# A chunked linear-attention mixer: V centred at its transposition, half-width level products, and a reordered last round

## What was changed

V's transposition becomes a product with `C_CENTER` (the unit matrix less the mean of each block of 64), so that the mean, its matmul and its subtraction go. The level products and `first` take only the columns that the masked copies keep: half the moving columns on TensorE, half the elements in the copies of ScalarE and VectorE, with strided reads and writes; the other half of `pp` is zeroed once. In round 0 and at the end of round 3 matmuls are added whose result nobody reads (`unused`: 20 in round 0, 16 in the state chain of round 3). Heads 4 and 5 are scored in round 3, and their maxima taken before the state chain; heads 6 and 7 come in between the steps of the last norm, and the first two output products before that norm's last scaling is through on VectorE. The scores move to the places of projections that are no longer read, so that the weight slots are free early: SyncE's first four loads wait for `r2` of round 3 and the further ones for no head. The first slot's split comes after head 4 on ScalarE and ahead of `lo5` on VectorE. The DMA for `memx` stands behind all heads in ScalarE's order.

```diff
-C_ID, C_ONES, C_BLK1, C_BLK64, C_ROPE, C_ROPEI, C_DUP, C_DUPR = range(8)
+C_ID, C_ONES, C_BLK1, C_CENTER, C_ROPE, C_ROPEI, C_DUP, C_DUPR = range(8)
...
-    const[:, C_BLK64] = same / CH
+    const[:, C_CENTER] = np.eye(P) - same / CH
...
-    OT = O1 + 20 * K
-    sm = [at(f"sm{j}", [P, 384], OT + 1536 * j) for j in range(8)]
+    dead = lambda t: e["O_P"] + (t * TW * 4 + 31) // 32 * 32
+    sm = [at(f"sm{j}", [P, 384], dead((T_K, T_R)[j // 4]) + 1536 * (j % 4)) for j in range(8)]
...
     def sync(sp):
         for g in lanes:
-            sp.wait_ge(YD.sems[g], RWKV_ALL)
+            CD.wait(sp, g, 3, "r2")
...
+    def half(x, lv, w):
+        return x.rearrange("p a (n k b) -> p a n k b", k=2, b=1 << lv)[:, :, :, w, :]
+    def half_of(x, lv, w):
+        return x.rearrange("p (n k b) -> p n k b", k=2, b=1 << lv)[:, :, w, :]
+    def packed(x, lv):
+        return x.rearrange("p (a n b) -> p a n b", a=4, b=1 << lv)
...
         def product(i, lv):
-                CA.done(act.activation(pp[g][:, :, :], ps[:, 4 * g, 0:T].rearrange("p (a b) -> p a b", a=4), ACT.Copy),
+                CA.done(act.activation(half(pp[g][:, :, :], lv, 0), packed(ps[:, 4 * g, 0:P], lv), ACT.Copy), g, f"c{lv}")
         def applied(i):
+            if i == 3:
+                exponentials(4)
         def variance(i):
-                YD.wait(act, g, i, "yc")
+                YD.wait(act, g, i, "yd")
                 YA.done(act.activation(yq[g][:, :], y1[g][:, :], ACT.Square), g, "yq")
+            if i == 3:
+                turned_copy(0)
+                turned_copy(1)
...
             applied(i)
+            if not more:
+                exponentials(5)
             preload(act, ACT.Sqrt)
...
-        turned_copy(0)
+        preload(act, ACT.Exp)
+        exponentials(6)
+        head(0)
+        turned_copy(2)
+        exponentials(7)
+        head(1)
         high(3)
-        turned_copy(1)
-        head(0)
+        for k in range(2, 8):
+            if k < 7:
+                turned_copy(k + 1)
+            head(k)
+            if k == 4:
+                split_first(0, 0)
         for g in lanes:
             act.wait_ge(YD.sems[g], RWKV_ALL)
         act.dma_start(e["memx"][:, :, :], A["memT"]).then_inc(e["mem_in"], 16)
-        preload(act, ACT.Exp)
-        for k in range(2, 9):
-            if k < 6:
-                exponentials(k + 2)
-            if k < 8:
-                turned_copy(k)
-            head(k - 1)
-            if k == 6:
-                split_first(0, 0)
...
                 for w, name in enumerate(("x0", "t0")):
-                    cd(i, g, name, dve.copy_predicated(xx[g][:, w, :, :].rearrange("p (h b) c -> p h b c", h=2),
+                    cd(i, g, name, dve.copy_predicated(xx[g][:, w, :, w:CH:2].rearrange("p (h b) c -> p h b c", h=2),
...
                     cd(i, g, f"z{lv}" if w and lv < 5 else f"x{lv}", dve.copy_predicated(
-                        xx[g][:, w, :, :], level(lv, w).to_broadcast([P, 4, CH]),
+                        half(xx[g][:, w, :, :], lv, w), level(lv, w).to_broadcast([P, 4, CH >> (lv + 1), 1 << lv]),
...
-        def mean(i):
+        def outputs(i):
                 yd_(i, g, "yd", dve.tensor_tensor(y1[g][:, CH:T], ps[:, 4 * g, CH:T], y1[g][:, CH:T], ALU.add))
-            for g in lanes:
-                YT.wait(dve, g, i, "mu")
-                yd_(i, g, "yc", dve.tensor_tensor(y1[g][:, :], y1[g][:, :], ps[:, 4 * g, 0:T], ALU.subtract))
+            if i == 3:
+                reciprocal(4)
+                reciprocal(5)
+                scaled(6)
...
         for g in lanes:
             masked(0, g)
+            dve.memset(pp[g][:, :, :], 0.0).then_inc(pre_d, 1)
...
+            else:
+                scaled(4)
+                scaled(5)
+                tops(4)
+                tops(5)
+                for k in range(4):
+                    reciprocal(k)
             state(i)
-            mean(i)
+            outputs(i)
...
             inverse(i)
             if more:
                 first(i + 1)
+            else:
+                tops(6)
             normed(i)
-        low_part(3)
         for k in range(8):
-            if k < 4:
-                maxima(k + 4)
-            if 1 <= k < 5:
-                reciprocal(k + 3)
-            if k == 6:
+            if k < 2:
+                reciprocal(k + 6)
+            if k == 1:
+                low_part(3)
+            if k == 5:
                 split_first(0, 0)
...
-                ins = pe.transpose(bank(i, g, "tv")[:, T + b * P:T + (b + 1) * P],
-                                   tiles(2 * i + g)[2][:, b * P:(b + 1) * P], ident[:, :])
+                ins = pe.matmul(bank(i, g, "tv")[:, T + b * P:T + (b + 1) * P],
+                                tiles(2 * i + g)[2][:, b * P:(b + 1) * P], blk[:, 1, :], start=True, stop=True)
...
+        def unused(bank, n):
+            for _ in range(n):
+                mm(ps[:, bank, 384:512], blk[:, 0, :], blk[:, 0, :], start=True, stop=True)
         def chunk_products(i):
+                    unused(0, 5)
         def first(i):
+                elif g:
+                    unused(5, 9)
-                    ins = mm(ps[rows(cc ^ turned), 4 * g + hd, o:o + CH], t_ if turned else n_, n_ if turned else t_,
+                    ins = mm(ps[rows(cc ^ turned), 4 * g + hd, o:o + CH // 2], t_ if turned else n_,
+                             n_[:, 1:CH:2] if turned else t_[:, 0:CH:2], start=True, stop=True)
         def applied_v(i):
+                if i == 0 and g:
+                    unused(3, 6)
         def product(i, lv):
-                        ins = mm(ps[rows(1 - cc), 4 * g, u * CH:(u + 1) * CH], lm[g][rows(cc), hd, b, 0:CH],
-                                 xx[g][rows(cc), 0, u, :], start=True, stop=True)
+                        ins = mm(ps[rows(1 - cc), 4 * g, u * HC:(u + 1) * HC], lm[g][rows(cc), hd, b, 0:CH],
+                                 half_of(xx[g][rows(cc), 0, u, :], lv, 0), start=True, stop=True)
         def doubled(i, lv):
-                        ins = mm(ps[f, 4 * g + 1, u * CH:(u + 1) * CH], pp[g][f, u, :], xx[g][f, 1, u, :], start=True, stop=True)
+                        ins = mm(ps[f, 4 * g + 1, u * HC:(u + 1) * HC], pp[g][f, u, :], half_of(xx[g][f, 1, u, :], lv, 1),
...
                 for g in lanes:
+                    if i == 3 and (c, g) != (1, 0):
+                        unused(2, 4)
                     CD.wait(pe, g, i, "n2" if c == 1 else "s2")
...
             for g in lanes:
+                if i == 3 and g == 0:
+                    unused(2, 4)
                 CD.wait(pe, g, i, "s3")
...
-        def mean(i):
-            for g in lanes:
-                YD.wait(pe, g, i, "yd")
-                YT.done(mm(ps[:, 4 * g, 0:T], blk[:, 1, :], y1[g][:, :], start=True, stop=True), g, "mu")
...
             if not more:
                 scores(2)
+                scores(4)
...
             if not more:
                 scores(3)
+                scores(5)
...
             else:
-                for k in range(4, 8):
-                    scores(k)
-            mean(i)
+                scores(6)
+                turned_p(0)
             if more:
                 chunk_products(i + 1)
             variance(i)
             if more:
                 first(i + 1)
+        scores(7)
+        turned_p(1)
         inverse(3)
-        turned_p(0)
         for k in range(8):
-            if k < 7:
+            if 1 <= k < 7:
                 turned_p(k + 1)
...
         mixer["sync"](sp)
         for r in range(RING):
             load(first + r, r)
-        sp.wait_ge(mixer["lo"], mixer["lo_all"])
...
         stream(first + 4, mlp.n0 + 4)
+        sp.wait_ge(mixer["lo"], mixer["lo_all"])
```

More of the change, by code:

```diff
@@ L173, in make_mixers @@
     m8 = at("m8", [P, 2, 8], e["O_HL"] + 9 * K + 640)
-    OT = O1 + 20 * K
-    sm = [at(f"sm{j}", [P, 384], OT + 1536 * j) for j in range(8)]
-    pt = [at(f"pt{j}", [P, 3, P], OT + 12 * K + 1536 * j) for j in range(2)]
-    sx_ = at("sx_", [P, 8, 4], OT + 15 * K)
+    dead = lambda t: e["O_P"] + (t * TW * 4 + 31) // 32 * 32
+    sm = [at(f"sm{j}", [P, 384], dead((T_K, T_R)[j // 4]) + 1536 * (j % 4)) for j in range(8)]
+    pt = [at(f"pt{j}", [P, 3, P], dead(T_V) + 1536 * j) for j in range(2)]
+    sx_ = at("sx_", [P, 8, 4], dead(T_V) + 3 * K)
     def steps(name, names, later=None):
@@ L212, in make_mixers @@
     softmax = lambda k: f"sm{k} ma{k} mb{k} ng{k} "
[L213 to L217, removed]
+    top = lambda k: f"ma{k} mb{k} ng{k} "
+    HD = Steps([sem("att_d")], "".join(softmax(k) for k in range(4)) + "sm4 sm5 " + top(4) + top(5) + "rc0 rc1 rc2 rc3 rc4 rc5 sm6 " +
+               top(6) + softmax(7) + "rc6 lo0 rc7 " + " ".join(f"lo{k}" for k in range(1, 8)))
+    HA = Steps([sem("att_a")], "".join(f"ea{k} eb{k} " for k in range(6)) + "pc0 pc1 ea6 eb6 h0 pc2 ea7 eb7 h1 " +
+               "".join(f"pc{k + 1} h{k} " for k in range(2, 7)) + "h7")
```

(31 more changed lines are left out.)

42 lines of the change are left out of this document (22 added, 20 removed).

## The computation

```python
def step(state, inp):
    r_t, w_t, k_t, v_t, kk_t, a_t = inp
    sa = jnp.einsum('bhvk,bhk->bhv', state, -kk_t)
    state = (state * w_t[:, :, None, :] + sa[..., None] * (kk_t * a_t)[:, :, None, :]
             + v_t[..., None] * k_t[:, :, None, :])
    return state, jnp.einsum('bhvk,bhk->bhv', state, r_t)
...
mean = jnp.mean(y, axis=-1, keepdims=True)
var = jnp.mean(jnp.square(y - mean), axis=-1, keepdims=True)
yn = ((y - mean) * lax.rsqrt(var + RWKV_LN_EPS)).reshape(B, S, RWKV_WIDTH)
...
h = h + jnp.concatenate([y_rwkv, y_att], axis=-1) @ w_mix_out[l]
```

## Baseline

| | us |
|---|---|
| median of 3 runs (lowest to highest) | 2660.44 (2657.66 to 2661.72) |
| profiled execution | 2660.84 |
| its span | 2659.1 |
| mean granted TensorE clock | 0.996 of full speed |
| round 0 of the mixer begins its `applied_v` | 296.06 |
| round 3 begins its `applied_v` | 405.61 |
| `mix_out` begins | 454.84 |

### Its profile

How to read it: one execution, slowest core, us unless ns; L and a number is a source line. 1 busy time by engine, 2 the same in 40 slices (tenths; PEclk the granted TensorE clock), 3 DMA queues, 4 the chain that set the end, 5 groups by cost and what they waited for, 6 DMA issues and landing times.

```text
span 2659.1 us, 45943 instructions
## 1 busy us (share of the span) xinstructions
PE 2622.8 (99%) x16858; PEld 2256.8 (85%) x16858; DVE 1943.4 (73%) x2965; ACT 1387.7 (52%) x2150; POOL 148.0 (6%) x162
## 2 busy tenths in 40 slices
PE   9999899999999999999999999999999999999998
PEld 8888787889888888888888888888888888888886
DVE  6778686777877877878887666578877756765675
ACT  6556565666544534435554454345455535553553
POOL 5600001301000000000000000000000000000000
PEclk9999999999999999999999999999999999999999
DMA  7555102555788888887778855677665655565554
GB/s 262 177 187 178 54 4 112 188 194 195 271 302 280 281 301 278 292 285 282 278 272 307 289 179 182 203 276 281 244 206 190 196 191 183 190 198 190 182 190 150
DMA packets 159503, 578.41 MB, mean 218 GB/s; under 512 B 18224, under 2 KB 18768, under 8 KB 158288
## 3 DMA queue, kind: packets, MB, share of 16 engines
q1 hardware_dynamic: 156368, 563.61, 61.3%
q10 hardware_dynamic: 1936, 9.44, 0.9%
q0 software_dynamic: 1008, 2.71, 0.4%
HBM read 572.81 MB, written 2.11 MB: 216 GB/s over the span
## 4 chain that ended last, share of the span: by engine, by line
PE 96%; DVE 3%; ACT 1%; issue 0%; DMA 0%; SPq 0%; ACTq 0%; DVEq 0%
PE ps L2663 34%; PE ps L2667 18%; PE ps L2742 12%; PE ps L2743 12%; PE ps L2744 12%; PE ps L1106 1%; PE ps L1754 1%; DVE wlo L2220 0%; PE ps L1119 0%; PE ps L1130 0%; PE ps L1023 0%; DMA raw<-in_stream 0%; PE ps L2726 0%; PE ps L2727 0%; PE ps L2725 0%
## 5 line engine op out<-in xcount | busy, mean ns | idle before, releaser
L2220 DVE TENSOR_TENSOR wlo<-raw,whi 128x1024 fp32r<-128x1024 f32 x872 | 1060.2, 1232 | 516.5 <-ACT whi L1886 513.2
L1886 ACT ACTIVATE whi<-raw 128x1024 fp32r<-128x1024 f32 x872 | 906.0, 1057 | 782.1 <-PE ps L2667 371.3
L2663 PE MATMUL ps<-xn,whi 128*128 128x512 f32 x3760 | 941.1, 392 | 1.8 <-issue 0.7
L2663 PEld LDWEIGHTS ps<-xn,whi 128*128 128x128 f32 x3760 | 674.6, 188 | 122.3 <-issue 2.2
L2667 PEld LDWEIGHTS ps<-xn,wlo 128*128 128x128 f32 x3760 | 510.9, 191 | 37.0
L2667 PE MATMUL ps<-xn,wlo 128*128 128x256 f32 x3760 | 520.6, 282 | 0.0
L2742 PE MATMUL ps<-whi,act_in 128*128 128x512 f32 x1120 | 436.0, 389 | 0.0
L2744 PE MATMUL ps<-whi,act_in 128*128 128x512 f32 x1120 | 435.7, 389 | 0.0
L2743 PE MATMUL ps<-wlo,act_in 128*128 128x512 f32 x1120 | 435.7, 389 | 0.0
L2742 PEld LDWEIGHTS ps<-whi,act_in 128*128 128x128 f32 x1120 | 210.2, 188 | 44.6 <-DVE wlo L2220 1.0
L2744 PEld LDWEIGHTS ps<-whi,act_in 128*128 128x128 f32 x1120 | 210.2, 188 | 43.8
(11 more groups left out here) (337 smaller groups left out, 2246.3 us busy)
## 6 DMA issues: line engine op xcount, KB each, us to landing
raw<-in_stream SPq DMA_DIRECT2D x872, 512.0 KB, 4.2
adaw<-in_ada SPq DMA_DIRECT2D x96, 512.0 KB, 5.5
adaq<-in_ada SPq DMA_DIRECT2D x96, 512.0 KB, 5.2
h<-in_xT SPq DMA_DIRECT2D x8, 256.0 KB, 8.0
memx<-in_memT ACTq DMA_DIRECT2D x1, 2048.0 KB, 9.2
gate_row<-gates POOLq DMA_DIRECT2D x2, 1024.0 KB, 7.0
lwa<-in_lora ACTq DMA_DIRECT2D x2, 512.0 KB, 4.6
lwa<-in_lora ACTq DMA_DIRECT2D x1, 1024.0 KB, 6.7
```

Source lines behind the costliest of these rows:

```text
L1886: act.activation(whi[:, r, :], raw[:, r, :], ACT.Copy).then_inc(hi_done, 1)
L2220: dve.tensor_tensor(wlo[:, r, :], raw[:, r, :], whi[:, r, :].bitcast(F32), ALU.subtract)\
L2663: return pe.matmul(ps[:, lin.bank(g, t), :], whi[:, (p0 + s) % RING, c * 512 + t * P:c * 512 + (t + 1) * P], x[:, 2 * s + c, :], start=s + ...
```

## Expected

TensorE, busy for 2622.8 of 2659.1 us, was taken as the bound. Levels -2.4, V +1.1, round 0 matmuls +1.4, `memx` +4.1 (including -2.3 before `mix_out`), clock +1.5: +5.7 on 2660.8 gives 2666.5 us, range 2655 to 2674.

## Timing with the edit

The kernel needs nearly the same time, 0.13% more.

The changed kernel takes 2663.2 us in the median of 20 runs (2661.16 to 2666.25), the kernel before 2659.89 (2657.52 to 2662.58, 20 runs); the ratio is 1.0013, with a 95% interval of 1.0007 to 1.0019. That is 3.3 us or 0.13% more: the interval lies above 1, and the difference is less than the 0.2% that a measurement tells from no change. The forecast was 2666.5, in a range of 2655 to 2674: the side was right, and the size came out of several errors that partly cancel, which is luck. The profiled execution took 2663.76 (span 2661.9).

What follows compares the result with a forecast made beforehand.

Steps and rivals of the forecast that it cites:

- `memx`: Border of `mix_out`: DMA issued behind the last head, landing late, slot 1 at 461.1 against 457.04: +4.1 us.
- The 1.5 us for the clock behind the stand: After TensorE's stand for `memx`: clock at 1.2 GHz for some 3 us of dense matmuls, +1.5 us.
- rival (c): Round 0: the added matmuls keep the clock full, -3.6 us, giving 2662.9 us; chance 0.16.
- The +1.4 for the matmuls without a reader: Round 0: added matmuls delay lane 1's work, 3.3 us less 1.9 covered by waits: +1.4 us.
- Rival (d): Thinner level products let the clock fall in another round, up to 3.6 us each: 2670, with two 2674; chance 0.14.
- From the state chain to `mix_out`: End of round 3, norm and heads: `mix_out` starts at 452.5 instead of 454.84, -2.3 us.
- The +2.9 for the 16 matmuls: Round 3's state chain: added matmuls cost 3.5 us where TensorE waited 0.63, +2.9 us.
- the loop from the third head to `mix_out`: Six heads took 9.6 us; 1 us taken off because two heads' exponentials left, half of that on the path.
- Levels: Rounds 0 to 2: weight loads hold TensorE's pace, so half columns save mainly on VectorE's copies: -2.4 us; round 3 taken at 0.
- V centred: V's transposition as a matmul: +0.44 us beside the projection, +0.66 over three later rounds, together +1.1; mean hidden in rounds 0 to 2.
- Its part beside the projection: V's centring where TensorE is never free: 0.11 us more, four times, +0.44 us.

Runs made afterwards that it cites:

- the early DMA: Changed kernel with the DMA for `memx` issued behind head 2 on ScalarE instead of behind the last head: 2655.61 us, ratio 0.9986.
- the fastest kernel here: Changed kernel with the DMA for `memx` issued behind head 2 and without the 16 matmuls of round 3: 2651.75 us, ratio 0.9972.
- the kernel with the late DMA: Kernel before with only the DMA for `memx` moved behind the last head on ScalarE: 2670.11 us, ratio 1.0034.

## Afterwards

### Why the prediction came out as it did

**`memx`: right, and somewhat larger.** The wait that was to end last ends last, and two kernels that move only this DMA meet their forecasts of the time within 0.5 us. The term was mis-sized in the transfer: 7.5 us were taken, "nearer to the lower as the weights will be in"; it took 8.8, the upper row's 9.2 nearly:

```profile
memx<-in_memT ACTq DMA_DIRECT2D x1, 2048.0 KB, 8.8
```

The 1.5 us for the clock behind the stand is what the table has, but not for the reason given: the clock was at 0.50 for 5.3 us of matmuls (458.35 to 463.7), not for 3, and the first eight alone took 1.7 us longer. With the early DMA the stretch from slot 1 to the end takes 2201.1 us, 2.4 less than here, so the agreement is partly luck.

**Round 0: wrong, rival (c) was the case.** The +1.4 for the matmuls without a reader is right as their own price (6.5 us against 5.1 up to `applied_v`), though the waits that it names add up to 1.5 and not to the 1.9 that it takes off. What failed is that they were worth nothing to the clock, and the reason given against (c), "the clock fell at 324, 25 us behind them". Taking them out costs 4.0 us in the changed kernel and 2.3 in the one with V and half columns; there the clock falls at 299 to 301 first, directly behind the waits that they fill. Rival (d)'s mechanism, that thinner levels let the clock fall, is seen in these two kernels, but in round 0 and not in another: the three kernels with whole columns and without the 20 matmuls have no fall before 323. That (c)'s own sum, 2662.9, is so near the measured 2663.2 is luck, as the other stretches differ from its terms by up to 1.7 us either way.

**From the state chain to `mix_out`: right in sign, -4.0 instead of -2.3.** The +2.9 for the 16 matmuls was about right (3.4 to the squares). The squares stand 29.2 us behind `applied_v`, 29.4 before; the third head follows 9.3 us behind the squares, 9.6 forecast. What is mis-sized is the loop from the third head to `mix_out`: 1 us was taken off its 9.6, and it takes 6.9. The clock isn't why, though it was at 0.50 in parts of this loop before: the kernel with V, half columns and the 20 matmuls keeps the old order of heads, has 1.00 from 435 to 450 and takes the old 9.6 us:

```profile
438.68 0.70 PE L1300 MATMUL ps<-pt,proj 128*128 128x256 f32 x2 [2.09 <-ACT pt L499]
...
448.30 4.34 PE L2676 MATMUL ps<-act_in,whi 128*128 128x512 f32 x16 [0.29 <-DVE act_in L991]
```

So it is the new order that takes 2.8 us off the loop. That the exponentials that left it lay wholly on the path, not half, would explain most of it; no run moves them alone.

**Levels: right in mechanism, -3.5 to -4.3 instead of -2.4.** The wait of the earlier trace rows, 3.5 us, is 1.3 after, 2.2 less and close to the term. Three things taken at 0 were not 0: TensorE's waits for ScalarE's copies (0.6 and 0.5 us in the kernel with all columns), the wait of the first product of `applied` for `xx` (0.6), and all of round 3 (1.3). That the columns don't set TensorE's pace is shown: half of them took 0.04 us off a product. That the load does is worked out, from the earlier trace rows and from the loads' mean of 134 ns in both kernels. By the Trainium skill's rule (TensorE: Matmul & The Clock Gate, Part 3, The mechanism), which lets a load overlap running matmuls only where it goes to another group of rows, the columns would stand beside the load, and an estimate from it and the prediction's rows asks for 0.4. These traces don't agree with it, and they decide.

**V centred: +0.1 in rounds 1 and 2, where +0.2 was forecast**; that the mean was hidden there is shown, for round 0 the clock covers it. Its part beside the projection is below the spread of that stretch. V wasn't undone in the changed kernel.

### What to carry to other kernels

When a DMA issue is moved in an in-order engine, add its whole time to landing to the new place, and then ask for each engine that waits for it what stands behind that wait: here ScalarE asked for the data before a split, though its first use of them comes several operations later, and moving the issue back is worth 7.6 us. Filler matmuls must be judged by the clock column in the place where they stand, each group by itself: of the two in this change one earns 4 us and the other costs 2 to 4, and the one that earns costs 3.5 us where it is put into the kernel before. One trace is not enough for this, as the clock can fall elsewhere in the next execution; medians over many say more. And a part that gains alone need not add: the fastest kernel here is the whole change less two of its steps.

### What the runs showed that was not expected

The half copies don't all get cheaper. From level 2 on a VectorE copy takes 0.30 us instead of 0.44; at level 1, where the elements stand in pairs, four take 1.49 us against 1.58 for whole ones; the four of `first`, every second element, take 1.27 us against 1.41. Timeline of the changed kernel, round 1:

```profile
334.27 1.27 DVE L846 COPY_PREDICATED xx<-mk,ps 128x128 f32<-128x128 int32 x4
...
339.73 1.49 DVE L856 COPY_PREDICATED xx<-mk,ps 128x128 f32<-128x128 int32 x4 [1.18 <-PE ps L1165]
...
347.11 0.29 DVE L856 COPY_PREDICATED xx<-mk,ps 128x128 f32<-128x128 int32 x1 [0.31 <-PE ps L1165]
```

TensorE sometimes waits for nothing that the profile names, always in the same burst of short matmuls ahead of the state. In the kernel before it was 1.33 us in round 0, 2 us ahead of the fall of the clock:

```profile
321.56 0.29 PE L1160 MATMUL ps<-pa,tm 64*64 64x64 f32 x5 [1.33 <-issue]
```

With 20 matmuls more, the same 1.33 stand in round 2, and the clock doesn't fall there; in the changed kernel it is 0.18, in round 2, and with V alone there is none in round 0. So edits that only shift TensorE's instructions move this wait from round to round. Its size differs between executions of the same instructions as well: 0.91 in round 0 of the kernel with the late DMA, 0.18 to 0.49 in round 2 of those that agree with the changed kernel up to there; the early DMA's 0.45 stands 2 us ahead of its fall. Whether it is why the clock held in round 0 with V alone, and why the 20 matmuls cost 3.5 us in the kernel before, stays open: no run tells it apart.
